# Cache and output transposes placed one by one between projection pieces of a diff-attention layer

**Profiler page.** The page is one execution under the profiler, slowest core; times in us unless marked ns, Lnnn a source line. Parts: engine busy times, 40 slices in busy tenths (PEclk is TensorE's granted clock), DMA queues, the critical chain, the costliest instruction groups (busy, mean ns, idle before and its releaser), DMA issues.

```text
span 2151.1 us, 38238 instructions; the slowest of 8 cores (2122.5 to 2151.1 us)
## 1 busy us (share of the span) xinstructions
PE 1902.0 (88%) x15016; PEld 1157.3 (54%) x15016; DVE 776.9 (36%) x1522; ACT 483.7 (22%) x764; POOL 192.2 (9%) x242
## 2 busy tenths in 40 slices
PE   1458599999999998699799999999999999999995
PEld 1334278677667766478645444545454454545442
DVE  2733413433443344322521325151432515143258
ACT  2722124444444543400410000000000000000004
POOL 0010111221121111010000000000000000000000
PEclk9998799999999999899889999999999999999998
DMA  6764383773764553696054543454354345345204
GB/s 159 244 56 40 38 96 53 76 75 46 84 75 53 70 66 108 134 155 87 1 99 58 79 75 47 75 79 55 65 79 70 49 79 79 51 68 79 40 1 176
DMA packets 278198, 167.77 MB, mean 78 GB/s; under 512 B 137905, under 2 KB 266929, under 8 KB 273144
## 3 DMA queue, kind: packets, MB, share of 16 engines
q0 software_dynamic: 248368, 114.06, 42.5%
q1 hardware_dynamic: 29656, 51.26, 7.6%
HBM read 257.89 MB, written 21.45 MB: 130 GB/s over the span
## 4 chain that ended last, share of the span: by engine, by line
PE 81%; DVE 8%; DMA 4%; issue 4%; ACT 2%; DVEq 0%; SPq 0%; another core or an unknown queue 0%; ACTq 0%; POOLq 0%
PE score L695 16%; PE score L698 16%; PE bank L714 15%; PE bank L514 7%; PE bank L488 3%; PE bank L597 3%; PE bank L665 3%; PE score L665 3%; PE bank L498 3%; PE score L560 2%; DMA xs<-xin 2%; PE score L429 2%; PE bank L429 2%; PE bank L624 1%; DMA wo<-w_out 1%
## 5 line engine op out<-in xcount | busy, mean ns | idle before, releaser
L695 PE MATMUL score<-n2T,wgu 128*128 128x512 bf16 (+1 forms) x2112 | 367.6, 327 | 1.5 <-DVE n2T L1142 1.3
L698 PE MATMUL score<-n2T,wgu 128*128 128x512 bf16 (+1 forms) x2112 | 364.7, 326 | 0.0
L714 PE MATMUL bank<-wd,actT 128*128 128x512 bf16 x1584 | 344.3, 379 | 11.1 <-DVE hres L1196 7.3
L1172 DVE TENSOR_TENSOR actT<-score,sgt 128x512 bf16<-128x512 f32 x132 | 73.7, 559 | 622.1 <-ACT sgt L890 622.1
L1196 DVE TENSOR_TENSOR hres<-bank,hres 128x512 f32<-128x512 f32 x396 | 271.5, 691 | 69.6 <-PE bank L714 68.9
L695 PEld LDWEIGHTS score<-n2T,wgu 128*128 128x128 bf16 x2112 | 178.9, 98 | 176.4 <-issue 5.8
L698 PEld LDWEIGHTS score<-n2T,wgu 128*128 128x128 bf16 x2112 | 178.9, 98 | 166.2
L890 ACT ACTIVATE sgt<-score 128x512 f32<-128x512 f32 x132 | 64.8, 491 | 903.0 <-PE score L698 903.0
L714 PEld LDWEIGHTS bank<-wd,actT 128*128 128x128 bf16 x1584 | 154.0, 98 | 198.2 <-issue 14.9
L836 ACT ACTIVATE pt<-score,cols 128x1024 bf16<-128x1024 f32 x128 | 141.9, 1115 | 178.8 <-PE score L560 90.9
L514 PEld LDWEIGHTS bank<-w,xO 128*128 128x128 bf16 x2048 | 118.9, 98 | 14.9 <-issue 3.0
(11 more groups left out here) (222 smaller groups left out, 1731.2 us busy)
## 6 DMA issues: line engine op xcount, KB each, us to landing
wgu<-w_gate POOLq DMA_DIRECT2D x22, 1024.0 KB, 9.6
wgu<-w_up POOLq DMA_DIRECT2D x22, 1024.0 KB, 13.7
wd<-w_down POOLq DMA_DIRECT2D x11, 2048.0 KB, 12.9
xs<-xin SPq DMA_DIRECT2D x17, 1024.0 KB, 9.0
w<-w_in POOLq DMA_DIRECT2D x32, 512.0 KB, 7.9
y<-hres SPq DMA_DIRECT2D x9, 1024.0 KB, 3.9
ktm<-ck POOLq DMA_DIRECT2D x16, 512.0 KB, 6.7
vc<-cv POOLq DMA_DIRECT2D x16, 512.0 KB, 9.6
```

Of the source, the lines that this page charges most:

```text
L695: mm = pe.matmul(bkf(bA)[:, 0:n], lhsT=wgu[pair % 2][:, c, 0, sub * 128:(sub + 1) * 128], rhs=n2T[:, c, c0:c0 + n], start=(c == 0), stop=( ...
L698: mm = pe.matmul(bkf(bB)[:, 0:n], lhsT=wgu[pair % 2][:, c, 1, sub * 128:(sub + 1) * 128], rhs=n2T[:, c, c0:c0 + n], start=(c == 0), stop=( ...
L714: mm = pe.matmul(bkf(b), lhsT=actT[g % 2][:, i, tt * 128:(tt + 1) * 128], rhs=wd[g % 2][:, i, cb * 512:(cb + 1) * 512], start=(i == 0), st ...
L1172: dve.tensor_tensor(out=actT[g % 2][:, i, c0:c0 + n], in0=bkf(b)[:, 0:n], in1=sgt[k[0] % 2][:, 0:n], op=ALU.mult).then_inc(free[b], 1)
```

**Old kernel.**

| | us |
|---|---|
| median of 3 runs | 2150.23 (2149.62 to 2153.62) |
| the profiled execution | 2152.16 |
| its slowest core's span (core 7) | 2151.1 |
| other cores' spans | 2122.5 to 2147.6 |
| TensorE busy in it | 1902.0 (88%) |
| VectorE, ScalarE, GpSimd busy | 776.9, 483.7, 192.2 |

**Reference program.**

```python
def _diff_attention(q, k, v, bias, mask, lam, g_subln, lambda_init):
    k2 = k.reshape(b, lk, DIFF_HEADS, 2, HALF_DIM)
    logits = (jnp.einsum('bqhmd,bkhmd->bhmqk', q, k2) * ATT_SCALE + bias[None, :, None])
    logits = jnp.where(mask, logits, NEG_INF)
    a = jax.nn.softmax(logits, axis=-1)
    wts = a[:, :, 0] - lam * a[:, :, 1]
    o = jnp.einsum('bhqk,bkhe->bqhe', wts, v)
    return _rmsnorm(o, g_subln, SUBLN_EPS) * (1.0 - lambda_init)

# per layer
u, q, k, v = _project(h, g_mix, w_in)
a = _pool_mixer(u, w_pool, pool_scale)
h = h + concat([a, b_attention]) @ w_out
h = h + (silu(n @ w_gate) * (n @ w_up)) @ w_down        # n = rmsnorm(h)
```

**Change tried.** Before, the three thirds of the first cache lead a head's list, the second cache's three and the two output transposes come together behind the fourth projection piece. After, one of these eight follows each of the projection pieces 0 to 5, 9 and 13; the output transposes take turns 3 and 4, ahead of the second cache. With no projections left (head 7) the eight stand in that same order.

```diff
 def _order(h):
 
+    rest = _projections(h + 1) if h < 7 else []
+    turns = [(("ct", h, s, i), 1100) for s in range(2) for i in range(3)] if h >= 0 else []
+    if h > 0:
+        turns[3:3] = [(("ot", h - 1, 0), 1100), (("ot", h - 1, 1), 200)]
+
     fill = []
-    if h >= 0:
-        fill += [(("ct", h, 0, i), 1100) for i in range(3)]
-    rest = _projections(h + 1) if h < 7 else []
-    fill += rest[:4]
-    if h >= 0:
-        fill += [(("ct", h, 1, i), 1100) for i in range(3)]
-    if h > 0:
-        fill += [(("ot", h - 1, 0), 1100), (("ot", h - 1, 1), 200)]
-    fill += rest[4:]
+    for i in range(len(rest)):
+        fill.append(rest[i])
+        if i in (0, 1, 2, 3, 4, 5, 9, 13) and turns:
+            fill.append(turns.pop(0))
+    fill += turns
     if h < 0:
         return [f[0] for f in fill]
     total = sum(f[1] for f in fill) or 1
```

**Effect.** Change in run time: -0.45%.

| | before | after |
|---|---|---|
| median, us | 2150.23 | 2141.6 |
| ratio to before | | 0.9955, 95% interval 0.9935 to 0.9975 |
| profiled: slowest core's span | 2151.1 (core 7) | 2140.5 (core 6) |
| profiled: all cores | 2122.5 to 2151.1 | 2119.5 to 2140.5 |

So it is faster: by 0.45% or 9.7 us by the ratio, by 8.6 us by the medians. The medians are over all runs; the ratios leave out those in which the cores of a die ran at a lower clock, and are what the text goes by.

What follows compares the result with a forecast made beforehand. TensorE was taken to bound attention heads 0 to 7, busy 90 to 95% of most stretches. Removing 29.4 us of waits and adding 19.6 (2.8 per head, seven heads) gave -9.8, so 2140.5 us, range 2130 to 2150, chance of faster 0.74.

Steps and rivals of the forecast that it cites:

- Removed waits, 29.4 us: Heads 0 to 7: TensorE waits of 20.4 (third cache transpose), 6.0 (third query group) and 3.0 us (first) should nearly all go.
- Two direct successions at the key groups: Per head, second own key group behind first, meta keys behind second: each waits about 0.9 us for a ScalarE copy.
- Two more successions: Per head, second cache transpose behind first query group, outputs behind second: about 0.5 us each for a bank ScalarE drains.
- The strongest way to the other side: ScalarE inside a 1.12 us exponential when groups end: four places cost 1.2 us more each; about 2164 us, 2153 with a third.

**Why the prediction was right, and where its sum was wrong.**

**The main cause.** The transposes of the first key cache no longer stand together at a head's start, where VectorE is behind, and two things follow. TensorE does not stand for about 2.6 + 0.4 us there, and its clock does not fall to 1.2 GHz right after. Of the 9.6 us by which the attention became shorter on one core, 4.6 are less idle time and 5.0 less busy time for the same matmuls. The clock alone accounts for more than half of the gain: with the wait filled instead of shortened, attention became 5.9 us shorter (mean of the cores), where the change gives 8.2. With the first cache's transposes alone spread out the kernel took 0.9956 of the time before (interval 0.9941 to 0.9971); the whole change took 0.9955 (0.9935 to 0.9975), and 0.9976 (0.9962 to 0.9989) in a second timing. The other part, the second cache's and the outputs' transposes placed one by one, made the kernel slower when done alone: 1.0037 (1.0021 to 1.0053).

**The sum came out; one of its terms was mis-sized and three were missing.** The prediction was 9.8 us faster, from 29.4 us of waits removed and 19.6 added; 9.7 were measured by the ratio, 8.6 by the medians. Point by point:

- *Removed waits, 29.4 us: right.* All three kinds (third cache transpose, query group behind the caches, third query group behind the output transposes) are gone from the trace after.
- *Two direct successions at the key groups, 0.9 us each: right.* They wait 0.94 us each, 6.6 + 5.6 us in all. A projection group keeps its bank, a transpose inside it takes the only other one, and the next group wants the bank that the first has just filled. The Trainium skill, "Perfetto Trace Analysis", section "Optimizing Tensor Performance", says that independent matmul groups should rotate through different PSUM banks, so that draining one overlaps the next. In this kernel, with two banks in turn, a transpose put inside a group undid that overlap, and the next group waited 0.94 us.
- *Two more successions, about 0.5 us each: mis-sized.* The second set of cache transposes behind the first query group waits 1.1 us (7.7 in all), because ScalarE is still at exponentials and normalisation when that group ends: at the start of head 2 it takes up its copy 0.7 us later. The output transposes behind the second query group wait for nothing, and own keys behind the last query group, which the sum left out, wait up to 0.5 (1.6).
- *Left out: the value products.* Their waits for VectorE to drain an output bank grew by 4.8 us, from 10.5 to 15.3 (0.8 to 0.9 in each of seven heads, where six had 0.16). The trace shows VectorE at the postponed copies and the normalisation just before. In head 7, 2.1 us of wait for the second cache are new, since its transposes come later. With these the added waits are 28.4 us, not 19.6. Smaller waits, mostly for probabilities, shrank by 3.6 us, which the sum had not either. By waits alone the change would have been worth only the 4.6 us by which TensorE's idle time fell on one core.
- *Left out: the clock.* TensorE's busy time for the same 6610 matmuls fell by 5.0 us. Before, the clock fell to 1.2 GHz at 3 or 4 head starts on every core, and a query group took 5.30 us there instead of 3.62. The profile had shown it: the mean of the query matmuls of 512 columns was 415 ns, and that of the full key matmuls, equal in shape, 379. The prediction took the waits from the profile and the durations as given. (Four falls at 1.7 us would be 6.8 us; why the busy time fell by only 5.0 is not worked out.) Filling the wait with 40 useless transposes, with no wait shortened, made the kernel 0.9953 of before (0.9940 to 0.9967), with no fall left and 6.8 us less in the query matmuls of a core. The ratio is that of the whole change.

So 8.8 us of added waits too few stood against 5.0 us of clock and 3.6 us of smaller waits that the sum did not have: -9.8 + 8.8 - 5.0 - 3.6 = -9.6 us, the change of that core's attention. The direction was reasoned; that the size came out was luck.

The strongest way to the other side was that ScalarE would be caught in an exponential at each of four places per head, for 1.2 us more each. It happened in part at one of them, behind the first query group (1.1 us in place of 0.5, the longest 1.4); the key groups waited their 0.94 us as expected. The price given for it, about 2164 us, was mis-added: four places of 1.2 us in seven heads are 33.6 us, so 2174, and a third of them 2152.

**The two parts do not add up.** Attention became 9.7 us shorter with the first cache's part and 7.7 longer with the other, which would leave 2.0, but the whole change has 8.2 and 7.6. The other part alone kept the wait at the head's start and had the clock fall at six starts instead of four; once the first part is there, no fall is left to be added. That is 3.4 us of the difference of about 6; the rest is open.

**What stays open.** Attention is 7.6 to 8.2 us shorter in both profiles of the changed kernel, yet the two timings say 9.7 and about 5. Ahead of the attention, where the change does nothing, the two executions differ by 3.8 us already (297.5 and 301.3 us, means over the cores, and 300.9 before). The stage behind it took 4.6 and 6.6 us more (170.3 us before, 174.9 and 176.9 after): its waits for the output weights are 3.8 us per core before and 7.5 and 9.6 after (means over the cores, one execution each), and from 0.0 to 12.2 from one core to the next. They were above those of before in all five other profiles, by 1.0 us in the kernel with the useless transposes and by 3.2 to 5.8 in the others. So part of the gain was given back to waits for weights; why, no run here isolates.

**What to carry to other kernels.**

Before moving small pieces on the engine that bounds the kernel, list who holds each buffer of the rotation: a piece put inside a group that keeps its buffer turns two buffers into one for whoever comes next. Compare the mean durations of equal instructions in the profile of before: matmuls of one shape at 415 and 379 ns meant here that the clock fell somewhere, and an idle stretch ahead of the slow ones cost its own length and the slow stretch behind it. Place long work where the draining engine is known to be late, and try a change in parts: here one part gave the whole gain and the other cost time.

**What the runs showed of the hardware.**

After a wait of about 2.6 us and one of 0.43, with one small transpose between them, TensorE's clock fell to 1.2 GHz, though not each time: the same start of a head had a fall at four of six heads on core 7, and at none where the wait was filled with work. The longest of the six waits, 2.94 us, had none. With the second cache's and the outputs' transposes alone placed one by one, the waits at the head's start were the same (2.56 to 2.94 and 0.43 us), but the clock fell at six of six on seven cores, 78.5 us apart. So the length of the wait alone does not decide it; that it matters when the wait comes is what these rows suggest, and no run isolates it. A fall costs 1.7 us here (5.30 us for 3.62), more than half of the wait ahead of it.
